# Index scores of a sparse attention as two full-array products over stacked high and low parts, with both slabs of index queries moved one step earlier

## The chip, the cores and the metric

The kernel is one program on one core of a Trainium2 chip. The metric is the time of one execution on the device in microseconds, the median of several runs. TensorE (PE) does the matrix products, ScalarE (ACT), VectorE (DVE) and GpSimd (POOL) work beside it, and SyncE's queue (SP) loads the weights. PEld is TensorE's load of the stationary operand.

## What is computed

Two transformer blocks over 512 tokens of width 1024 in float32. The first block begins with a projection of the normalised rows that yields queries, keys and values of three attentions; the change is in the first of these, where an index decides which keys each query sees:

```
s = jnp.einsum('bqhd,bkd->bqhk', iq_b, ik).astype(jnp.float32) * IDX_DIM ** -0.5
score = jnp.einsum('bqh,bqhk->bqk', iw_b, jax.nn.relu(s))
score = jnp.where(admissible[None], score, -jnp.inf)
_, idx = lax.top_k(score, k_sel)
```

There are 8 index heads of 64 numbers and one shared index key per token. Besides, the block has a stick-breaking attention, an attention over 256 memory rows, gates and a feed-forward layer; the second block has a chunked linear recurrence and a dilated attention.

## The kernel before

Every engine has its own instruction list, written by hand, and the engines wait for each other by semaphores. Matrices are split into a high part, rounded to the type that TensorE multiplies in one pass, and a low part, the rest. A full product is three: high by high, low by high, high by low. Weights come in slabs: SyncE loads one into `raw`, ScalarE rounds it into `w_hi` (`split_hi`, L1692), GpSimd subtracts for `w_lo` (L662, L682), TensorE multiplies into banks, and ScalarE and VectorE empty the banks. There are two buffers of each kind, so slabs alternate.

The change lies in the stage that computes the attention over the memory rows. It is a loop of 20 steps that each engine runs in its own order. In step n TensorE computes the memory logits of unit n (`mkT`, `cqT`, 16 units), transposes the probabilities of unit n-3 (L1031), multiplies those of unit n-4 with the values (`probT`, `mv`), then computes an index score if one is due, and last some products of slabs of the projection, which the table `BESIDE_C` spreads over the steps: an entry names a stage, a slab, its first step and the number of steps. `iq` 0 and 1 are the two slabs of index queries (four heads each), `aqk` 0 the first slab of queries of the sparse attention. A pair `b, k` of that table is three products of 512 columns. A step that holds two pairs has six such products.

Scores are due at `SCORE_STEPS` (6 to 11 and 14 to 19), twelve in all: `j` 0 to 11, for pairs of heads 0 to 3 and for token tiles 1 to 3, so 256, 384 and 512 keys wide in turn. One score covers two heads, one in rows 0 to 63 of the array, the other in rows 64 to 127, in two banks (2 and 3 for the first six, 0 and 1 for the rest). It waits until its slab of queries is emptied by ScalarE and VectorE, and until the relus of the score before have left its banks (`x_relu`).

ScalarE in step n: relus of the score of step n-1 (`index_relus`), the copy of the transposed probabilities of unit n-3, the exponents of unit n, and `beside`: when a slab had its last products in step n-1 it empties it, and when a slab had its first products in step n-1 it splits the next slab's weights. `index_queries` (L1859) empties a query slab into `iq_hi`. VectorE in step n: sums of the scores of step n-2 into `masks` (`index_sums`), the row minimum of the logits of unit n (L2444), on which ScalarE's exponents wait, the scaling of the probabilities of unit n-1, then its share of emptying: `index_queries_low` (L2415) subtracts the high parts from the banks into `iq_low` when ScalarE's copies are done.

Of the kernel before, what the change touches and what calls it, by code (L numbers as in the profile page):

```python
# [19 lines left out]
F32 = mybir.dt.float32  # L20
F32R = mybir.dt.float32r
ALU = mybir.AluOpType
ACT = mybir.ActivationFunctionType
# [3 lines left out]
P = 128  # L27
S = 512
# [133 lines left out]

BESIDE_C = [("iq", 0, 0, 5), ("iq", 1, 5, 8), ("aqk", 0, 13, 7)]
BESIDE_A = [("bqk", s, 8 * s, 8) for s in range(4)]
SCORE_STEPS = [6, 7, 8, 9, 10, 11, 14, 15, 16, 17, 18, 19]
IK_W = 72
# [23 lines left out]
def score_bank(j):  # L192

    return 2 if j < 6 else 0
# [32 lines left out]
def _program(nc, A, ctx):  # L227
# [3 lines left out]
    def place(name, kib, words, dtype=F32, parts=P):  # L231
        return nc.alloc_sbuf_tensor_at(name, [parts, words], dtype, offset=SB0 + int(kib * 1024))

    def arena(name, kib, words, dtype=F32, parts=P):
        return place(name, ARENA + kib, words, dtype, parts)

    def sem(name):
        return ctx.enter_context(nc.semaphore(name))
# [53 lines left out]
    cqT = arena("cqT", 0, 4 * S)  # L292
    yc_hi, yc_lo = arena("yc_hi", 0, 4 * S, F32R), arena("yc_lo", 8, 4 * S, F32R)
    mkT, mv = arena("mkT", 64, 4 * N_MEM), arena("mv", 68, 2 * HALF)
    iq_hi, iq_low = arena("iq_hi", 16, 4 * S, F32R), place("iq_low", 0, 4 * S, F32R)
    ik_hi, ik_low = arena("ik_hi", 24, S, F32R), place("ik_low", 8, S, F32R)
    relu = arena("relu", 74, 4 * S)
    iw_row = arena("iw_row", 26, S, parts=8)
    masks, work = arena("masks", 48, PACK), arena("work", 53, PACK)
# [119 lines left out]
    dl_gap, dl_factor = sem("dilated_gaps"), sem("dilated_factors")  # L419
    dp_norm, dp_tr, dp_copied, dp_pv = (sem(n) for n in ("dilated_scaled", "dilated_transposed", "dilated_copied", "dilated_outputs"))  # L420
    z_first, z_first_sig = sem("first_head_gate"), sem("first_head_gate_sigmoid")
    iq_lo = sem("first_index_query_lo")
    seam_lo, rows_made = sem("seam_slab_lo_piece"), sem("projected_rows_gained")
    first_lo = sem("first_slabs_lo")
    out_done = sem("out_done")
# [415 lines left out]
    def _(pe):  # L841
        def mm(out, lhsT, rhs, start, stop, **kw):
            return pe.matmul(out, lhsT, rhs, start=start, stop=stop, **kw)  # L843
# [208 lines left out]
        slot = wait_slab("ik", 0, 0, 0)  # L1052
# [9 lines left out]
        for step in range(16 + LAG_OUT):  # L1062
            if step < 16:
                h, t = divmod(step, 4)
                attn_logits(U_C + step, lambda u: mm(banks[:, 4 + u % 2, 0:N_MEM], cqT[:, h * S + t * P:h * S + (t + 1) * P],
                                                     mkT[:, h * N_MEM:(h + 1) * N_MEM], True, True))
            if 0 <= step - LAG_T < 16:
                u = step - LAG_T
                attn_transposes(U_C + u, prob[(U_C + u) % 4], 2)
            if step >= LAG_OUT:  # L1070
                u = step - LAG_OUT
                h, t = divmod(u, 4)
                pe.wait_ge(at_trc, U_C + u + 1)
                if u == 0:
                    pe.wait_ge(iw_made, 1)
                if t == 0 and h >= 1:
                    pe.wait_ge(at_lo, h)
                for m in range(2):
                    ins = mm(banks[:, 7, t * P:(t + 1) * P], mv[:, m * HALF + h * P:m * HALF + (h + 1) * P],
                             probT[(U_C + u) % 2][:, m * P:(m + 1) * P], m == 0, m == 1)  # L1080
                ins.then_inc(at_out, 1)
            if step == 1:
                pe.wait_ge(ev_v, EV_V["ik"] + 1)
                for t in range(NT):
                    ins = pe.transpose(banks[:, 7, 8 * t:8 * t + 8], iw_row[:, t * P:(t + 1) * P], const("ident")[0:8, 0:8])
                ins.then_inc(iw_T, 1)
            for j, pair, t in score_pairs(step):
                pe.wait_ge(ev_a, EV_A["iq"] + 1 + pair // 2)
                pe.wait_ge(ev_v, EV_V["iq"] + 1 + pair // 2)
                if j:  # L1090
                    pe.wait_ge(x_relu, 2 * j)
                for n, (queries, keys) in enumerate(((iq_low, ik_hi), (iq_hi, ik_low), (iq_hi, ik_hi))):
                    for b in range(2):
                        rows = slice(64 * b, 64 * b + 64)
                        ins = mm(banks[:, score_bank(j) + b, 0:(t + 1) * P], queries[rows, pair * S + t * P:pair * S + (t + 1) * P],
                                 keys[rows, 0:(t + 1) * P], n == 0, n == 2)
                        if n == 2:
                            ins.then_inc(x_mm, 1)
            if step == 13:
                pe.wait_ge(x_relu, 12)  # L1100
            products_beside(BESIDE_C, step)

# [563 lines left out]
    def _(act):  # L1666
# [189 lines left out]

        def index_queries(i, s, j, slot):
            for b in range(2):
                ins = act.activation(iq_hi[:, (2 * s + b) * S:(2 * s + b + 1) * S], banks[:, 2 * slot + b, :], ACT.Copy)  # L1859
            ins.then_inc(ev_a, 1)  # L1860

        def index_relus(step):
# [412 lines left out]
    def _(dve):  # L2275
# [133 lines left out]
            dve.tensor_tensor(ik_low[64:128, :], banks[0:64, 2 * slot, :], ik_hi[0:64, :].bitcast(F32), ALU.subtract).then_inc(ev_v, 1)  # L2409

        def index_queries_low(i, s, j, slot):
            dve.wait_ge(ev_a, EV_A["iq"] + s + 1)
            for b in range(2):
                c = slice((2 * s + b) * S, (2 * s + b + 1) * S)
                ins = dve.tensor_tensor(iq_low[:, c], banks[:, 2 * slot + b, :], iq_hi[:, c].bitcast(F32), ALU.subtract)  # L2415
            ins.then_inc(ev_v, 1)

        def score_row(t):
# [561 lines left out]
```

## Time and profile before

| | us |
|---|---|
| median of 3 runs (1526.5 to 1527.66) | 1526.58 |
| the profiled execution | 1525.8 |
| its span, first to last instruction | 1524.0 |
| TensorE busy | 1504.9 |
| VectorE busy | 707.8 |
| GpSimd busy | 679.0 |
| ScalarE busy | 605.0 |

Busy means that an instruction of the engine was at work; it does not say that the next could not have started, as TensorE's products overlap. The span is shorter than the execution by what lies before the first and behind the last instruction. The loop described above lies between about 67 and 131 us of the span.

### The profile page before, as it was taken

To read this page: it belongs to the slowest core of one execution; us is meant where nothing else is said; L and a number is where in the kernel's file an instruction comes from. 1 tells how busy PE (TensorE), PEld (TensorE's weight loads), DVE (VectorE), ACT (ScalarE), POOL (GpSimd) and SP (SyncE) were. 2 spreads that over 40 slices of the span, in tenths; PEclk is the share of its full clock that TensorE was granted. 3 is DMA by queue.
4 is the path that set the end of the run, shared out by engine and by line. 5 is a ranking of instruction groups with operands and counts; after the bars stand their busy time and mean duration, and the time that the engine had idled before them with its cause. 6 is when DMAs were issued, how large, how long until landed. Compare 5 with 4: busy or idle time off the path is not lost.

```text
span 1524.0 us, 19776 instructions
## 1 busy us (share of the span) xinstructions
PE 1504.9 (99%) x7608; PEld 1249.6 (82%) x7608; DVE 707.8 (46%) x1185; ACT 605.0 (40%) x925; POOL 679.0 (45%) x303
## 2 busy tenths in 40 slices
PE   8999999999999999999999999999999999999998
PEld 7777967977888888888888887888878888888887
DVE  4258866483324326565655004740026237355733
ACT  6353255673323325222221114522253543447552
POOL 6323465335555536343434343434442444445232
PEclk9999999999999999999999999999999999999999
DMA  7314213434433323433332224533421222332121
GB/s 250 104 56 131 91 56 91 108 80 125 138 84 103 124 83 97 111 83 110 83 110 83 111 83 60 111 98 97 134 73 62 84 84 88 102 110 102 52 90 56
DMA packets 152646, 148.42 MB, mean 97 GB/s; under 512 B 11088, under 2 KB 121680, under 8 KB 152444
## 3 DMA queue, kind: packets, MB, share of 16 engines
q1 hardware_dynamic: 147780, 139.24, 31.6%
q10 hardware_dynamic: 4792, 8.15, 1.6%
q8 instruction: 51, 0.84, 0.2%
q14 instruction: 23, 0.19, 0.0%
HBM read 137.87 MB, written 3.21 MB: 93 GB/s over the span
## 4 chain that ended last, share of the span: by engine, by line
PE 89%; issue 3%; DVE 2%; POOL 2%; ACT 2%; DMA 1%; ACTq 0%; SPq 0%; POOLq 0%; DVEq 0%
PE banks L843 86%; PE banks L872 2%; POOL w_lo L662 1%; PE banks L1031 1%; POOL w_lo L682 1%; DMA sq<-in_c_sq 1%; PE banks L1504 0%; ACT w_hi L1692 0%; DMA vec_rows<-in_norm_a 0%; ACT k L2179 0%; DVE sp_lo L2544 0%; DVE head_ms L2815 0%; ACT h_hi L1772 0%; POOL head_rs L806 0%; DVE banks L2810 0%
## 5 line engine op out<-in xcount | busy, mean ns | idle before, releaser
L662 POOL TENSOR_TENSOR w_lo<-raw,w_hi 128x2048 fp32r<-128x2048 f32 x103 | 476.7, 4629 | 578.5 <-ACT w_hi L1692 578.5
L843 PE MATMUL banks<-h_hi,w_hi 128*128 128x512 f32 (+1 forms) x904 | 348.0, 385 | 0.9 <-POOL w_lo L682 0.6
L843 PE MATMUL banks<-h_lo,w_hi 128*128 128x512 f32 (+1 forms) x904 | 341.4, 378 | 1.1 <-DVE h_lo L2349 1.1
L843 PE MATMUL banks<-h_hi,w_lo 128*128 128x512 f32 (+1 forms) x888 | 336.0, 378 | 0.0
L1692 ACT ACTIVATE w_hi<-raw 128x2048 fp32r<-128x2048 f32 (+2 forms) x123 | 233.2, 1896 | 206.4 <-PE banks L843 201.8
L843 PE MATMUL banks<-w_hi,h_hi 128*128 128x512 f32 (+1 forms) x544 | 199.7, 367 | 0.0
L843 PEld LDWEIGHTS banks<-h_hi,w_hi 128*128 128x128 f32 x904 | 169.8, 188 | 35.3 <-issue 3.6
L843 PE MATMUL banks<-w_hi,h_lo 128*128 128x512 f32 (+1 forms) x544 | 198.2, 364 | 0.0
L843 PE MATMUL banks<-w_lo,h_hi 128*128 128x512 f32 (+1 forms) x544 | 198.1, 364 | 0.0
L843 PEld LDWEIGHTS banks<-h_lo,w_hi 128*128 128x128 f32 x904 | 169.9, 188 | 31.0 <-DVE h_lo L2349 1.5
L843 PEld LDWEIGHTS banks<-h_hi,w_lo 128*128 128x128 f32 x888 | 166.6, 188 | 31.9
L682 POOL TENSOR_TENSOR w_lo<-raw,w_hi 128x512 fp32r<-128x512 f32 x88 | 119.0, 1375 | 130.5 <-ACT w_hi L1692 118.6
L843 PEld LDWEIGHTS banks<-w_hi,h_lo 128*128 128x128 f32 x544 | 102.5, 188 | 16.4
L843 PEld LDWEIGHTS banks<-w_hi,h_hi 128*128 128x128 f32 x544 | 102.6, 189 | 16.2 <-issue 0.6
L843 PEld LDWEIGHTS banks<-w_lo,h_hi 128*128 128x128 f32 x544 | 102.6, 189 | 16.0
L2648 DVE TENSOR_TENSOR f_lo<-ff_prod,f_hi 128x512 f32 x22 | 104.3, 4741 | 2.7
L2035 ACT ACTIVATE ff_sig<-banks 128x512 f32<-128x512 f32 x22 | 13.2, 599 | 175.8 <-PE banks L843 175.8
L843 PE MATMUL banks<-w_hi,f_lo 128*128 128x512 f32 x176 | 68.5, 389 | 0.0
L843 PE MATMUL banks<-w_hi,f_hi 128*128 128x512 f32 x176 | 68.5, 389 | 0.0
L843 PE MATMUL banks<-w_lo,f_hi 128*128 128x512 f32 x176 | 68.5, 389 | 0.0
L2331 DVE TENSOR_SCALAR meansq<-sumsq 128x1 f32<-128x1 f32 (+2 forms) x16 | 4.0, 250 | 135.0 <-ACT junk L2004 130.9
L1972 ACT ACTIVATE gate<-banks,col 128x512 f32<-128x512 f32 x23 | 15.8, 689 | 125.9 <-PE banks L843 125.9
(357 smaller groups left out, 2322.4 us busy)
## 6 DMA issues: line engine op xcount, KB each, us to landing
raw<-in_w_in SPq DMA_DIRECT2D x56, 512.0 KB, 3.8
raw<-in_w_ffn_in SPq DMA_DIRECT2D x44, 512.0 KB, 4.7
raw<-in_w_in_a SPq DMA_DIRECT2D x32, 512.0 KB, 5.7
raw<-in_w_ffn_out SPq DMA_DIRECT2D x22, 512.0 KB, 3.9
raw<-in_w_ple_gate SPq DMA_DIRECT2D x16, 512.0 KB, 4.5
raw<-in_w_in_b SPq DMA_DIRECT2D x16, 512.0 KB, 4.5
raw<-in_w_out SPq DMA_DIRECT2D x8, 512.0 KB, 3.6
raw<-in_w_out_a SPq DMA_DIRECT2D x8, 512.0 KB, 4.4
```

Of the source, the lines that this page charges most:

```text
L662: pool.tensor_tensor(slot_of(w_lo, slot), slot_of(raw, slot), slot_of(w_hi, slot).bitcast(F32), ALU.subtract).then_inc(lo_made, 1)
L682: ins = pool.tensor_tensor(w_lo[:, c], raw[:, c], w_hi[:, c].bitcast(F32), ALU.subtract)
L843: return pe.matmul(out, lhsT, rhs, start=start, stop=stop, **kw)
L872: ins = pe.transpose(banks[:, transposed_bank(name, k), t * P:(t + 1) * P], rows(t)[:, k * P:(k + 1) * P], const("ident"))
L1031: ins = pe.transpose(banks[:, 6, kt * P:(kt + 1) * P], src[:, kt * P:(kt + 1) * P], const("ident"))
L1692: act.activation(slot_of(w_hi, slot, words), slot_of(raw, slot, words), ACT.Copy).then_inc(hi_made, 1)
L1972: act.activation(gate[slot][:], banks[:, 2 * slot, :] if logits is None else logits, ACT.Sigmoid, bias=col[:, ds(V_BGATE + KD * (s % 3) + ...
L2035: act.activation(ff_sig[:], banks[:, 2 * slot, :], ACT.Sigmoid).then_inc(ev_a, 1)
L2331: dve.tensor_scalar(meansq[:, c], pieces[:, :, 0], EPS, None, ALU.add).then_inc(n_ms, 1)
L2648: dve.tensor_tensor(lo, ff_prod[:], hi.bitcast(F32), ALU.subtract).then_inc(lo_ffn, 1)
```

## The change

For each of the 8 heads one block of 128 rows, `iq_stack`, takes the place of `iq_hi` and `iq_low`: its high part lies in the 64 rows in which the projection leaves the head, its low part in the other 64. Keys stand twice, as `ik_hi` over all 128 rows and `ik_low` over all 128, as before. A head's score is then the product of its stack with `ik_low` and with `ik_hi`, each over 128 rows, two instructions for a head and four for a pair of heads, where there were six over 64 rows. The product of low part by low part, left out before, is now in the sum.

ScalarE writes the high parts head by head, in 64 rows each, and raises a new semaphore after the first two heads of a slab; VectorE writes the low parts into the other 64 rows, and may begin when that semaphore is up.

In `BESIDE_C` the first slab of queries takes four steps instead of five, and the second runs from step 4 to 11 instead of 5 to 12. Both are emptied one step sooner; step 12 holds no products. `aqk` 0 begins in step 13 as before. `iq_stack` and `ik_low` have new places in memory.

```diff
--- before.py
+++ after.py
@@ -162,7 +162,7 @@
-BESIDE_C = [("iq", 0, 0, 5), ("iq", 1, 5, 8), ("aqk", 0, 13, 7)]
+BESIDE_C = [("iq", 0, 0, 4), ("iq", 1, 4, 8), ("aqk", 0, 13, 7)]
 BESIDE_A = [("bqk", s, 8 * s, 8) for s in range(4)]
 SCORE_STEPS = [6, 7, 8, 9, 10, 11, 14, 15, 16, 17, 18, 19]
 IK_W = 72
@@ -292,8 +292,7 @@
     cqT = arena("cqT", 0, 4 * S)
     yc_hi, yc_lo = arena("yc_hi", 0, 4 * S, F32R), arena("yc_lo", 8, 4 * S, F32R)
     mkT, mv = arena("mkT", 64, 4 * N_MEM), arena("mv", 68, 2 * HALF)
-    iq_hi, iq_low = arena("iq_hi", 16, 4 * S, F32R), place("iq_low", 0, 4 * S, F32R)
-    ik_hi, ik_low = arena("ik_hi", 24, S, F32R), place("ik_low", 8, S, F32R)
+    iq_stack, ik_hi, ik_low = place("iq_stack", 0, 8 * S, F32R), arena("ik_hi", 24, S, F32R), arena("ik_low", 16, S, F32R)
     relu = arena("relu", 74, 4 * S)
     iw_row = arena("iw_row", 26, S, parts=8)
     masks, work = arena("masks", 48, PACK), arena("work", 53, PACK)
@@ -419,7 +418,7 @@
     dl_gap, dl_factor = sem("dilated_gaps"), sem("dilated_factors")
     dp_norm, dp_tr, dp_copied, dp_pv = (sem(n) for n in ("dilated_scaled", "dilated_transposed", "dilated_copied", "dilated_outputs"))
     z_first, z_first_sig = sem("first_head_gate"), sem("first_head_gate_sigmoid")
-    iq_lo = sem("first_index_query_lo")
+    iq_lo, iq_first_hi = sem("first_index_query_lo"), sem("index_queries_first_hi")
     seam_lo, rows_made = sem("seam_slab_lo_piece"), sem("projected_rows_gained")
     first_lo = sem("first_slabs_lo")
     out_done = sem("out_done")
@@ -1089,13 +1088,10 @@
                 pe.wait_ge(ev_v, EV_V["iq"] + 1 + pair // 2)
                 if j:
                     pe.wait_ge(x_relu, 2 * j)
-                for n, (queries, keys) in enumerate(((iq_low, ik_hi), (iq_hi, ik_low), (iq_hi, ik_hi))):
-                    for b in range(2):
-                        rows = slice(64 * b, 64 * b + 64)
-                        ins = mm(banks[:, score_bank(j) + b, 0:(t + 1) * P], queries[rows, pair * S + t * P:pair * S + (t + 1) * P],
-                                 keys[rows, 0:(t + 1) * P], n == 0, n == 2)
-                        if n == 2:
-                            ins.then_inc(x_mm, 1)
+                for b in range(2):
+                    queries = iq_stack[:, (2 * pair + b) * S + t * P:(2 * pair + b) * S + (t + 1) * P]
+                    mm(banks[:, score_bank(j) + b, 0:(t + 1) * P], queries, ik_low[:, 0:(t + 1) * P], True, False)
+                    mm(banks[:, score_bank(j) + b, 0:(t + 1) * P], queries, ik_hi[:, 0:(t + 1) * P], False, True).then_inc(x_mm, 1)
             if step == 13:
                 pe.wait_ge(x_relu, 12)
             products_beside(BESIDE_C, step)
@@ -1856,7 +1852,11 @@
 
         def index_queries(i, s, j, slot):
             for b in range(2):
-                ins = act.activation(iq_hi[:, (2 * s + b) * S:(2 * s + b + 1) * S], banks[:, 2 * slot + b, :], ACT.Copy)
+                for r in range(2):
+                    h, rows = 4 * s + 2 * b + r, slice(64 * r, 64 * r + 64)
+                    ins = act.activation(iq_stack[rows, h * S:(h + 1) * S], banks[rows, 2 * slot + b, :], ACT.Copy)
+                if b == 0:
+                    ins.then_inc(iq_first_hi, 1)
             ins.then_inc(ev_a, 1)
 
         def index_relus(step):
@@ -2409,10 +2409,13 @@
             dve.tensor_tensor(ik_low[64:128, :], banks[0:64, 2 * slot, :], ik_hi[0:64, :].bitcast(F32), ALU.subtract).then_inc(ev_v, 1)
 
         def index_queries_low(i, s, j, slot):
-            dve.wait_ge(ev_a, EV_A["iq"] + s + 1)
+            dve.wait_ge(iq_first_hi, s + 1)
             for b in range(2):
-                c = slice((2 * s + b) * S, (2 * s + b + 1) * S)
-                ins = dve.tensor_tensor(iq_low[:, c], banks[:, 2 * slot + b, :], iq_hi[:, c].bitcast(F32), ALU.subtract)
+                if b:
+                    dve.wait_ge(ev_a, EV_A["iq"] + s + 1)
+                for r in range(2):
+                    c, rows, other = slice((4 * s + 2 * b + r) * S, (4 * s + 2 * b + r + 1) * S), slice(64 * r, 64 * r + 64), slice(64 - 64 * r, 128 - 64 * r)
+                    ins = dve.tensor_tensor(iq_stack[other, c], banks[rows, 2 * slot + b, :], iq_stack[rows, c].bitcast(F32), ALU.subtract)
             ins.then_inc(ev_v, 1)
 
         def score_row(t):
```

On TensorE, the first score stands in step 6 behind the transpositions and the products of probabilities and values. Before:

```order
L843 MATMUL banks<-mkT,cqT 128x256
L1031 MATMUL banks<-sq,prob_125 128x128 x2
L843 MATMUL banks<-probT_126,mv 128x128 x2
L843 MATMUL banks<-ik_hi,iq_low 128x256 x2
L843 MATMUL banks<-ik_low,iq_hi 128x256 x2
L843 MATMUL banks<-ik_hi,iq_hi 128x256 x2
L843 MATMUL banks<-h_hi,w_hi 128x512
```

With the change the pairs over 64 rows (x2 is the two heads) are gone, and each head has two products over the whole array:

```order
L842 MATMUL banks<-mkT,cqT 128x256
L1030 MATMUL banks<-sq,prob_124 128x128 x2
L842 MATMUL banks<-probT_125,mv 128x128 x2
L842 MATMUL banks<-ik_low,iq_stack 128x256
L842 MATMUL banks<-ik_hi,iq_stack 128x256
L842 MATMUL banks<-ik_low,iq_stack 128x256
L842 MATMUL banks<-ik_hi,iq_stack 128x256
L842 MATMUL banks<-h_hi,w_hi 128x512
```

The place among the other work is the same; the form and the number differ. On ScalarE, around the emptying of the second slab of queries (`iq_hi`, and `iq_stack` in the change; `probT` are copies of transposed probabilities, `prob` exponents, `w_hi` the split of weights, `relu` belongs to the seventh score), before:

```order
L1792 ACTIVATE probT_126<-banks 128x256
L1785 ACTIVATE prob_123,total<-prob_123,negmax 128x256
L1859 ACTIVATE iq_hi<-banks 128x512 x2
L1792 ACTIVATE probT_127<-banks 128x256
L1785 ACTIVATE prob_124,total<-prob_124,negmax 128x256
L1692 ACTIVATE w_hi<-raw 128x2048
L1870 ACTIVATE relu<-banks 128x256 x2
L1792 ACTIVATE probT_126<-banks 128x256
```

And with the change:

```order
L1788 ACTIVATE probT_126<-banks 128x256
L1781 ACTIVATE prob_121,total<-prob_121,negmax 128x256
L1857 ACTIVATE iq_stack<-banks 64x512 x4
L1788 ACTIVATE probT_125<-banks 128x256
L1781 ACTIVATE prob_122,total<-prob_122,negmax 128x256
L1788 ACTIVATE probT_126<-banks 128x256
L1781 ACTIVATE prob_123,total<-prob_123,negmax 128x256
L1688 ACTIVATE w_hi<-raw 128x2048
L1870 ACTIVATE relu<-banks 128x256 x2
L1788 ACTIVATE probT_125<-banks 128x256
```

The emptying has moved up by one copy and one exponent, which now stand between it and the split of weights. On VectorE at the same place (`masks` are sums of a score, `prob,negmax` minima, `iq_low` and `iq_stack` low parts of queries), before:

```order
L2433 SCALAR_TENSOR_TENSOR masks<-relu,iw,masks 128x512 x2
L2444 TENSOR_SCALAR prob_123,negmax<-banks 128x256
L2363 RECIPROCAL inverse<-total 128x1
L2364 TENSOR_SCALAR prob_122<-prob_122,inverse 128x256
L2415 TENSOR_TENSOR iq_low<-banks,iq_hi 128x512 x2
L2444 TENSOR_SCALAR prob_124,negmax<-banks 128x256
L2363 RECIPROCAL inverse<-total 128x1
```

And with the change:

```order
L2447 TENSOR_SCALAR prob_121,negmax<-banks 128x256
L2363 RECIPROCAL inverse<-total 128x1
L2364 TENSOR_SCALAR prob_124<-prob_124,inverse 128x256
L2418 TENSOR_TENSOR iq_stack<-banks,iq_stack 64x512 x4
L2436 SCALAR_TENSOR_TENSOR masks<-relu,iw,masks 128x512 x2
L2447 TENSOR_SCALAR prob_122,negmax<-banks 128x256
L2363 RECIPROCAL inverse<-total 128x1
L2364 TENSOR_SCALAR prob_121<-prob_121,inverse 128x256
L2447 TENSOR_SCALAR prob_123,negmax<-banks 128x256
```

The low parts now stand ahead of the sums of the sixth score (512 wide) and of the minimum behind them, where they stood behind both.

## Rows read from the trace of the kernel before

**Rows 1.** The page, engines: busy us (share of the span) and instructions.
```profile
PE 1504.9 (99%) x7608; PEld 1249.6 (82%) x7608; DVE 707.8 (46%) x1185; ACT 605.0 (40%) x925; POOL 679.0 (45%) x303
```
**Rows 2.** Timeline of TensorE, first two scores: start, us, instruction, [idle before].
```profile
86.44 0.39 PE L843 MATMUL banks<-ik_hi,iq_low 64*128 64x256 f32 x2 [0.48 <-DVE iq_low L2415]
...
89.76 0.44 PE L843 MATMUL banks<-ik_hi,iq_low 64*128 64x384 f32 x2
```
**Rows 3.** Timeline of TensorE, the transpositions that open five steps running.
```profile
95.98 0.38 PE L1031 MATMUL banks<-sq,prob 128*128 128x128 f32 x2
...
99.22 0.38 PE L1031 MATMUL banks<-sq,prob 128*128 128x128 f32 x2
...
102.62 0.38 PE L1031 MATMUL banks<-sq,prob 128*128 128x128 f32 x2
...
106.20 0.38 PE L1031 MATMUL banks<-sq,prob 128*128 128x128 f32 x2
...
108.68 0.38 PE L1031 MATMUL banks<-sq,prob 128*128 128x128 f32 x2
```
**Rows 4.** Timeline of TensorE, one 512-wide score and products behind it.
```profile
103.38 0.50 PE L843 MATMUL banks<-ik_hi,iq_low 64*128 64x512 f32 x2
103.72 0.40 PE L843 MATMUL banks<-ik_low,iq_hi 64*128 64x512 f32 x2
...
104.61 0.39 PE L843 MATMUL banks<-h_lo,w_hi 128*128 128x512 f32 x1
104.84 0.39 PE L843 MATMUL banks<-h_hi,w_lo 128*128 128x512 f32 x1
```
**Rows 5.** Timeline of TensorE, 256-wide products over 128 rows, back to back.
```profile
163.40 0.28 PE L843 MATMUL banks<-w_lo,h_hi 128*128 128x256 f32 x1
163.52 0.28 PE L843 MATMUL banks<-w_hi,h_lo 128*128 128x256 f32 x1
```
**Rows 6.** Timeline of ScalarE, copies of index keys and of the first query slab.
```profile
67.77 0.59 ACT L1854 ACTIVATE ik_hi<-banks 64x512 fp32r<-64x512 f32 x1 [2.94 <-PE banks L843]
68.37 0.59 ACT L1855 ACTIVATE ik_hi<-banks 64x512 fp32r<-64x512 f32 x1
...
83.83 1.07 ACT L1859 ACTIVATE iq_hi<-banks 128x512 fp32r<-128x512 f32 x2
```
**Rows 7.** Timeline of VectorE, low parts of keys and queries, sums of a score.
```profile
68.99 0.68 DVE L2408 TENSOR_TENSOR ik_low<-banks,ik_hi 64x512 fp32r<-64x512 f32 x1 [0.54 <-ACT ik_hi L1855]
69.69 0.68 DVE L2409 TENSOR_TENSOR ik_low<-banks,ik_hi 64x512 fp32r<-64x512 f32 x1
...
85.01 1.29 DVE L2415 TENSOR_TENSOR iq_low<-banks,iq_hi 128x512 fp32r<-128x512 f32 x2 [1.27 <-ACT iq_hi L1859]
...
107.21 1.60 DVE L2433 SCALAR_TENSOR_TENSOR masks<-relu,iw,masks 128x512 f32<-128x512 f32 x2
```
**Rows 8.** Timeline of ScalarE, the relus of the first score.
```profile
88.98 0.63 ACT L1870 ACTIVATE relu<-banks 128x256 f32<-128x256 f32 x2
```
**Rows 9.** Timeline of ScalarE, emptying the second slab of queries and what follows.
```profile
109.10 0.38 ACT L1792 ACTIVATE probT<-banks 128x256 f32<-128x256 f32 x1 [1.61 <-PE banks L1031]
109.38 0.50 ACT L1785 ACTIVATE prob<-prob,negmax 128x256 f32<-128x256 f32 x1
...
109.87 1.07 ACT L1859 ACTIVATE iq_hi<-banks 128x512 fp32r<-128x512 f32 x2
...
113.22 1.90 ACT L1692 ACTIVATE w_hi<-raw 128x2048 fp32r<-128x2048 f32 x1
115.02 0.64 ACT L1870 ACTIVATE relu<-banks 128x256 f32<-128x256 f32 x2
```
**Rows 10.** Timeline of TensorE, start of steps 13 and 15, the eighth score.
```profile
108.25 0.59 PE L843 MATMUL banks<-mkT,cqT 128*128 128x256 f32 x2
...
114.64 0.60 PE L843 MATMUL banks<-mkT,cqT 128*128 128x256 f32 x2
...
115.84 0.44 PE L843 MATMUL banks<-ik_hi,iq_low 64*128 64x384 f32 x2
```

## The prediction

> **What bounds the kernel now.** I began with the page's table of engine busy time. TensorE is at work for 99% of the span [rows 1], so whatever changes the length of its instruction stream, or makes it wait, reaches the end nearly one for one. Next I read the timeline of TensorE around the scores. It has one wait that the scores cause: 0.48 us ahead of the first one, for the low parts of the first slab of index queries [rows 2]. Then I read where that engine's steps begin, for the price of a score in place [rows 3], then inside one score and inside the products beside it [rows 4, 5], and last ScalarE and VectorE where they empty a slab of queries [rows 6 to 10]. The reader is to see there that each score already stands directly behind its releaser in two places, so that a chain made longer on ScalarE or VectorE becomes a wait of TensorE.
>
> **The products.** Steps that hold six products and no score take 2.48 us (106.20 to 108.68). With a 256-wide score a step takes 3.24, with 384 it takes 3.40, with 512 it takes 3.58 [rows 3]. So a score costs 0.76, 0.92 and 1.10 us in place today. The new score is four products over all 128 rows. Such products follow each other every 0.12 us at 256 columns [rows 5] and every 0.23 at 512 [rows 4]; for 384 no row of this form stands here, and I take the middle, 0.175. Four of each make 0.48, 0.70 and 0.92, so the savings are 0.28, 0.22 and 0.18 us, 0.68 for one set of three. There are four sets: **-2.7 us**. The other end: the first product behind a change of form follows 0.34 us before the next (103.38 to 103.72) where 0.23 is normal, 0.11 more. If all twelve new scores paid that on top, 1.3 us of the saving would go, which leaves -1.4. I take -2.7, since such a first step is also in the six-product steps that I subtract.
>
> This saving is odd at first sight. The two 64-row halves of a score do run side by side today: each pair of 512-wide products takes the time slot of one or a little more [rows 4]. By that alone three slots would become four and the score would get dearer. What speaks against it is the length of the steps: three slots of 0.12, 0.175 and 0.23 make 0.36, 0.53 and 0.69, and the measured cost is 0.40 us above it in each of the three widths. It is a fixed sum for each visit to the 64-row form, and it goes when the form goes. The Trainium skill has both halves of this: TensorEngine Tiling (Array Packing), section Key Properties, says that tiles work independently and that a change of tiling mode drains the engine, and its section Theoretical Speedup promises up to 2x for a contraction of 64. By the speedup alone the twelve scores would cost 2.1 us more; by the measured steps they cost 2.7 less.
>
> **Emptying a slab of queries.** ScalarE now writes four pieces of 64 rows instead of two of 128, and VectorE four low parts instead of two. A piece does not get cheaper with its rows: 64x512 takes 0.59 us on ScalarE, and of two 128x512 the second starts 0.48 after the first [rows 6]; on VectorE it is 0.68 to 0.70 for 64 rows and 0.61 from one to the next for 128 [rows 7]. Today it takes 2.47 us from the first copy to the last low part (83.83 to 86.30). Now VectorE may start behind two of the copies: one copy's pitch, 0.59, the hop of 0.11 us from ScalarE to VectorE (85.01 less the copies' end at 84.90), three pitches of VectorE and 0.68. With the 64-row pitches (0.60 and 0.70) that is 4.08 us, 1.61 more; with the 128-row ones (0.48 and 0.61) it is 3.69, 1.22 more. I take 1.61: the rows with 64 partitions, which also write to the other half of the partitions, are the nearest.
>
> **The first slab, one step sooner.** Call T the start on TensorE of the step in which the slab is emptied. ScalarE's copies begin at T+1.62 (108.25 to 109.87 at the second slab) [rows 9, 10]. The first score now comes two steps of 2.48 later and 1.20 into the third (114.64 to 115.84) [rows 10], at T+6.16. Low parts are ready at T+1.62+4.08+0.14=T+5.84 (0.14 is 86.44 less 86.30) [rows 2, 7]. So the wait of [rows 2] goes: **-0.48 us**. But the second score needs the relus of the first, and on ScalarE these stand behind the split of the next weights. They end at 89.61 and the second score starts at 89.76 [rows 2, 8], so that chain has no slack today: 5.93 us from 83.83. It grows by 1.61 and by one copy and one exponent, which the split, now a step earlier, has behind it in the queue and ahead of the relus: 0.28 and 0.49 [rows 9]. That makes 8.31. TensorE comes to the second score 3.32 less 0.28 after the first, at T+9.20, which is 7.58 after the copies begin. A new wait of **0.73 us** (0.34 with the short pitches).
>
> **The second slab, one step sooner.** It is now emptied in a step in which TensorE has no products left (the first slab of the next stage still begins in step 13): 2.48 less six times 0.23, 1.10 us. From the next step to the eighth score it is 7.59 us today (108.25 to 115.84) [rows 10], 7.31 with one cheaper score, so TensorE is there at T+8.41. The chain to it today: copies at 109.87, the eighth score at 115.84, 5.97 us, again with no slack, as the relus ahead of it end at 115.66 [rows 9]. What is longer: 1.61 for the emptying. On VectorE the sums of the sixth score, 1.60 us [rows 7], now stand behind the low parts and ahead of the next minimum, on which ScalarE's exponent waits. On ScalarE that exponent and one more copy now stand ahead of the split and the relus, 0.77. Together 9.95, so the score can start at T+11.57: a new wait of **3.16 us**, part of which will show ahead of the seventh score and of a transposition (2.77 with the short pitches). Queued behind the waiting exponent are that split of 1.90 us and the relus, and for these TensorE waits.
>
> **Sum.** -2.72 - 0.48 + 0.73 + 3.16 = +0.7 us; with the short pitches -0.1. The profiled execution took 1525.8 us (its span 1524.0 and 1.8 around it), 0.8 below the median of 1526.58; its own time would become 1526.5, the median **1527.3**. Later work keeps its order, and ScalarE and VectorE have caught up two scores later. The new keys' place in memory and one more semaphore are free: neither adds an instruction to TensorE, on which all the others wait.
>
> **Rivals.**
> A, the waits mostly don't come, since the chains are shorter than added up here. Then -2.72 and -0.48 stay: 1523.4 at best. For it: VectorE's pieces are independent and may overlap as 128-row pieces do. Against it: even those pitches leave 3.1 us of wait. It decides when the second chain is 3 us shorter than 9.95. In between lie times of 1524 to 1526.
> B, slower: full-array products lose the side-by-side running and nothing is saved. A score then pays four slots and the 0.40 as well: 0.53 more for three widths, +2.1 in place of -2.7, so +5.5 us and 1532.1; from +3.1 us the step would be one that can be measured. For it: pairs do run side by side. Against it: the fixed 0.40 in three widths. The Trainium skill's speedup for short contractions, named above, is this rival's rule.
> C, sooner isn't sooner: the first score still waits 0.48 us, because four copies and four low parts are on the way. +0.5 on the sum, 1527.8, inside the forecast.
>
> **Chances.** 0.2% is 3 us, about what a measurement of this kernel can tell from no change. Forecast (C in it): 0.72, from 1525.5 to 1529. A: 0.19, of which 0.1 below 1523.5. B or another wait behind the emptying: 0.09. So faster 0.1, same 0.81, slower 0.09. The upper bound takes the small saving: -1.4 - 0.48 + 0.73 + 3.16 = +2.0, 1528.6; the lower one is A's best. Range 1523.8 to 1529.0.
>
> **What will show it.** Right: a 512-wide score step near 3.40 us, 256 near 2.96; no wait before the first score; waits of TensorE for relus of 0.3 to 0.9 us before the second score and of 2 to 3 us before the eighth; ScalarE idle some 3.5 us for a minimum just ahead of that; 64-row pieces at 0.60 and 0.70. Wrong: no wait at the eighth score (A), or score steps as long as today (B).

## The result and the profile after

The changed kernel took 1530.11 us (median of 12 runs, 1529.23 to 1532.52), the kernel before 1526.85 beside it (12 runs, 1526.15 to 1528.75). The ratio is 1.0022, with a 95% interval of 1.0014 to 1.0029: slower by 0.22%, 3.3 us. The prediction gave 1527.3 and a range to 1529.0; the time lies above it.

The profiled execution of the changed kernel took 1530.76 us, its span 1529.0. The loop over the memory rows, from its first product of logits to the first product of the next slab, ran from 69.30 to 135.36 us, 66.06; before, from 67.57 to 130.60, 63.03. So +3.03 us lies inside the loop. (That the loop begins 1.73 later in this execution is not put down to the change: 1.09 of it is one wait for a load at the start of the program, which is 2.22 here and 1.13 before, and the other profiled executions below, of kernels with and without the stacks, begin it anywhere from 68.0 to 69.1.)

First what the prediction had looked for. TensorE's timeline after, the transpositions that open four steps running, answers to [rows 3]:

```profile
95.51 0.38 PE L1030 MATMUL banks<-sq,prob 128*128 128x128 f32 x2
...
98.92 0.38 PE L1030 MATMUL banks<-sq,prob 128*128 128x128 f32 x2
...
101.88 0.38 PE L1030 MATMUL banks<-sq,prob 128*128 128x128 f32 x2
...
105.07 0.38 PE L1030 MATMUL banks<-sq,prob 128*128 128x128 f32 x2
```

The steps with a score of 512, 256 and 384 take 3.41, 2.96 and 3.19 us, where they took 3.58, 3.24 and 3.40. The stacks save 0.17, 0.28 and 0.21 us a score, 0.66 a set, 2.64 in all.

ScalarE after, where it empties the second slab and what comes behind, answers to [rows 9]:

```profile
109.71 2.40 ACT L1857 ACTIVATE iq_stack<-banks 64x512 fp32r<-64x512 f32 x4
112.14 0.39 ACT L1788 ACTIVATE probT<-banks 128x256 f32<-128x256 f32 x1
115.92 0.51 ACT L1781 ACTIVATE prob<-prob,negmax 128x256 f32<-128x256 f32 x1 [3.40 <-DVE prob L2447]
...
117.23 1.90 ACT L1688 ACTIVATE w_hi<-raw 128x2048 fp32r<-128x2048 f32 x1
119.03 0.64 ACT L1870 ACTIVATE relu<-banks 128x256 f32<-128x256 f32 x2
```

Four pieces last 2.40 us, 0.60 each, as 64-row pieces were costed. ScalarE then stands idle for 3.40 us until VectorE has the row minimum, and the split of 1.90 us lies ahead of the relus. VectorE in that time has the low parts, the sums of the sixth score, and only then the minimum:

```profile
110.99 2.79 DVE L2418 TENSOR_TENSOR iq_stack<-banks,iq_stack 64x512 fp32r<-64x512 f32 x4 [1.36 <-ACT iq_stack L1857]
113.81 1.61 DVE L2436 SCALAR_TENSOR_TENSOR masks<-relu,iw,masks 128x512 f32<-128x512 f32 x2
115.45 0.42 DVE L2447 TENSOR_SCALAR_CACHE_REDUCE prob<-banks 128x256 f32<-128x256 f32 x1
```

TensorE after, at the first two scores and around the seventh and eighth, answers to [rows 2, 10]:

```profile
88.82 0.36 PE L842 MATMUL banks<-ik_low,iq_stack 128*128 128x256 f32 x1
...
91.86 0.41 PE L1030 MATMUL banks<-sq,prob 128*128 128x128 f32 x2 [0.52 <-ACT probT L1788]
...
92.89 0.41 PE L842 MATMUL banks<-ik_low,iq_stack 128*128 128x384 f32 x1 [0.18 <-ACT relu L1870]
...
113.88 0.36 PE L842 MATMUL banks<-ik_low,iq_stack 128*128 128x256 f32 x1 [0.31 <-issue]
...
116.93 0.41 PE L1030 MATMUL banks<-sq,prob 128*128 128x128 f32 x2 [0.29 <-ACT probT L1788]
117.18 0.61 PE L842 MATMUL banks<-probT,mv 128*128 128x128 f32 x4
119.81 0.47 PE L842 MATMUL banks<-ik_low,iq_stack 128*128 128x384 f32 x1 [2.02 <-ACT relu L1870]
120.08 0.52 PE L842 MATMUL banks<-ik_hi,iq_stack 128*128 128x384 f32 x1
...
121.04 0.63 PE L842 MATMUL banks<-h_hi,w_hi 128*128 128x512 f32 x1
121.46 0.63 PE L842 MATMUL banks<-h_lo,w_hi 128*128 128x512 f32 x1
...
123.53 0.38 PE L1030 MATMUL banks<-sq,prob 128*128 128x128 f32 x2
```

The wait ahead of the first score is gone, the waits at the second and the eighth have come. But look behind the eighth score: its 384-wide products start 0.32 us apart, where those of the second score start 0.18 apart (93.14 to 93.32), and the 512-wide ones behind it 0.42, where they are 0.23 apart elsewhere [rows 4]. The windows of that stretch (length; busy time and count of PE, PEld, DVE, ACT, POOL; granted clock; DMA) say why:

```profile
116.00:118.00 2.00, 1.49 (x8) 0.93 (x8) 1.89 (x9) 2.00 (x6) 0.00 (x0) 1.00 0.03 8
118.00:120.00 2.00, 0.19 (x1) 0.22 (x2) 0.00 (x0) 2.00 (x5) 0.80 (x1) 1.00 0.00 0
120.00:122.00 2.00, 2.00 (x7) 1.81 (x7) 1.05 (x2) 1.64 (x5) 2.00 (x3) 0.51 0.00 0
122.00:124.00 2.00, 2.00 (x10) 1.57 (x9) 1.86 (x4) 0.20 (x2) 2.00 (x2) 0.64 0.00 0
124.00:126.00 2.00, 2.00 (x12) 1.70 (x11) 1.90 (x4) 1.01 (x3) 0.59 (x1) 1.00 0.08 11
```

The same view of before, at its eighth score:

```profile
116.00:118.00 2.00, 2.00 (x12) 1.50 (x13) 1.68 (x3) 1.66 (x5) 2.00 (x3) 1.00 0.00 0
```

In the change TensorE is at work for 0.19 of 2.00 us (118 to 120), and then the granted clock is 0.51 and 0.64: the lower level, 1.2 GHz, for most of four microseconds. Before the change no wait in this loop was longer than 0.48 us. A busy share of 2.00 in those two windows would have hidden it; the clock's column and the distance of products show it.

### The profile page after: what moved, and what is told of

Read it like the earlier page. It is cut to its first block, busy times and chain, and to the rows that moved or that the text cites. A ratio compares the mean times of both kernels' runs of the same rounds, so it can differ in the third digit from the quotient of the medians.

```text
span 1529.0 us, 19736 instructions
## 1 busy us (share of the span) xinstructions
PE 1505.8 (98%) x7584; PEld 1253.0 (82%) x7584; DVE 710.7 (46%) x1189; ACT 609.0 (40%) x929; POOL 679.1 (44%) x303
## 4 chain that ended last, share of the span: by engine, by line
PE 88%; issue 3%; DVE 3%; ACT 2%; POOL 2%; DMA 1%; ACTq 0%; SPq 0%; POOLq 0%; DVEq 0%
PE banks L842 85%; PE banks L871 2%; POOL w_lo L661 1%; PE banks L1030 1%; DMA sq<-in_c_sq 1%; POOL w_lo L681 1%; PE banks L1500 0%; ACT w_hi L1688 0%; DMA vec_rows<-in_norm_a 0%; DVE sp_lo L2547 0%; ACT k L2179 0%; DVE head_ms L2818 0%; ACT h_hi L1768 0%; DVE sp_hi L2545 0%; DVE stick_a L2533 0%
```

## The experiments

Theory K: the waits are as forecast in kind, and the longest of them lowers TensorE's clock, which costs some 1.6 us that no term of the sum had. Rival R: the clock's fall is not what costs. In the first expectations it says that the products behind the wait are slow because of what else runs then, in the later ones that the waits alone explain the time. In the table, loop is from the first product of logits to the first of the next slab in the profiled execution; the last column is the ratio to the runs of before on the same chip, with its interval.

| kernel | loop, us | length | against before | median, us | ratio |
|---|---|---|---|---|---|
| before | 67.57 to 130.60 | 63.03 | | 1526.85 | |
| the change | 69.30 to 135.36 | 66.06 | +3.03 | 1530.11 | 1.0022 (1.0014 to 1.0029) |
| stacks, old steps | 68.71 to 134.69 | 65.98 | +2.95 | 1529.67 | 1.0017 (1.0008 to 1.0026) |
| old products, new steps | 68.16 to 131.72 | 63.56 | +0.53 | 1527.27 | 1.0004 (0.9995 to 1.0013) |
| 8 filler products | 68.01 to 132.47 | 64.46 | +1.43 | 1528.10 | 1.0009 (1.0000 to 1.0018) |
| 2 filler products | 68.65 to 133.14 | 64.49 | +1.46 | 1528.38 | 1.0013 (1.0004 to 1.0022) |
| split later | 68.24 to 131.97 | 63.73 | +0.70 | 1527.37 | 1.0004 (0.9995 to 1.0013) |
| sums first | 69.07 to 132.24 | 63.17 | +0.14 | 1527.16 | 1.0001 (0.9992 to 1.0010) |
| splits in gaps | 68.54 to 131.81 | 63.27 | +0.24 | 1527.39 | 1.0004 (0.9995 to 1.0013) |
| sums first, splits in gaps | 68.86 to 130.40 | 61.54 | -1.49 | 1525.84 | 0.9991 (0.9982 to 1.0000) |
| the same, old products | 68.41 to 130.80 | 62.39 | -0.64 | 1526.28 | 0.9996 (0.9987 to 1.0005) |
| products from step 12 | 68.77 to 132.54 | 63.77 | +0.74 | 1528.88 | 1.0015 (1.0006 to 1.0024) |
| sums first, splits in gaps, products from step 12 | 68.32 to 129.21 | 60.89 | -2.14 | 1524.44 | 0.9987 (0.9978 to 0.9996) |

Except for products from step 12 (told below) the loop's change and the ratio's part of 1526.8 us agree within 0.6 us in every row.

**Filler products**, the change with eight products ahead of the eighth score, written to a bank that nothing reads any more:

```diff
+            if step == 15:
+                pe.wait_ge(at_neg, U_C + 15)
+                for _ in range(8):
+                    mm(banks[:, 4, :], h_hi[:, 0:P], h_hi[:, 0:S], True, True)
             for j, pair, t in score_pairs(step):
```

> The changed kernel with eight extra products of 512 columns in step 15, ahead of the eighth score, into a bank that nobody reads (h_hi by h_hi; their result is not used). Eight at 0.23 us are 1.84 us, less than the 2.27 us for which TensorE stands there, so they end before the relus that the score waits for. Theory K, the granted clock: TensorE falls to its lower clock behind that wait because it did nothing in it, and 1.6 us are lost in the ten products that follow. Then with the extra products the clock stays at 1.00, the six products behind the eighth score take 1.4 us instead of 2.5, and the median is about 1528.5. Rival R, the products behind the wait are slow because of what else runs then (GpSimd's low parts of weights, relus, sums): the extra products change nothing and the median stays at 1530.1.

TensorE's timeline of this kernel:

```profile
116.22 2.09 PE L842 MATMUL banks<-h_hi 128*128 128x512 f32 x8
118.49 0.41 PE L842 MATMUL banks<-ik_low,iq_stack 128*128 128x384 f32 x1 [0.17 <-ACT relu L1874]
```

and its windows:

```profile
118.00:120.00 2.00, 1.83 (x10) 1.41 (x9) 0.38 (x1) 2.00 (x8) 2.00 (x2) 1.00 0.00 0
120.00:122.00 2.00, 2.00 (x13) 1.70 (x12) 1.90 (x3) 0.73 (x2) 2.00 (x3) 1.00 0.00 0
```

The eighth score still starts when its relus are done, the waits of 0.52, 0.18, 0.31 and 0.29 us are as in the change, and only the clock differs. The loop is 66.06 - 64.46 = 1.60 us shorter, and the median 2.0 lower. Useless work on TensorE made the changed kernel faster. K holds, and R falls in both its readings: the waits and the other engines' work are the same.

**Two fillers** instead of eight.

```diff
-                for _ in range(8):
+                for _ in range(2):
```

> The changed kernel with two idle-time products of 512 columns ahead of the eighth score instead of the eight of the earlier run (their result is overwritten, the kernel's own work is complete). They fill some 0.5 us of the 2.27 us, so that an unbroken gap of about 1.7 us is left, between those that left the clock at 1.00 (up to 1.4 us) and those behind which it fell (2.1 us and more). Theory K with the length of the unbroken gap deciding: either 1528.1 us as with eight (clock 1.00), or 1530.1 us as with none (clock 0.5 behind it); no time in between. Rival V (the clock's fall hangs on the idle share of a longer stretch, to which two products add little): the clock falls as with none.

The timeline, then the window behind:

```profile
116.87 0.71 PE L842 MATMUL banks<-h_hi 128*128 128x512 f32 x2
119.13 0.41 PE L842 MATMUL banks<-ik_low,iq_stack 128*128 128x384 f32 x1 [1.56 <-ACT relu L1874]
```

```profile
120.00:122.00 2.00, 2.00 (x14) 1.69 (x13) 1.63 (x3) 1.28 (x4) 2.00 (x2) 1.00 0.00 0
```

With a wait of 1.56 us left the clock stayed at 1.00, and the loop is as long as with eight fillers. Eight of the 11 runs took 1527.85 to 1528.81, as K gave for a clock that stays; three took 1529.42 to 1529.77, near what it gave for one that falls, but of these only one has a lower mean clock than the rest (0.998; the other two 0.999 and 1.000), so what made them longer is open. V, by which two products change nothing, falls.

**The halves of the change.** Stacks with the old table of steps, and the old products with the new table:

```diff
-BESIDE_C = [("iq", 0, 0, 4), ("iq", 1, 4, 8), ("aqk", 0, 13, 7)]
+BESIDE_C = [("iq", 0, 0, 5), ("iq", 1, 5, 8), ("aqk", 0, 13, 7)]
```

> One part of the change alone: the stacks with two full-array products a score, and the table of steps as before (first slab over five steps, second from step 5 to 12). The products save 2.6 us. The wait before the first score grows from 0.48 to about 2.1 us, as emptying takes 1.61 longer and nothing is moved up; the seventh score waits 1.6 to 1.9, the second and the eighth 0.5 each. Sum about +1.7, median 1528.5 under the theory that the ledger of waits is right and that no wait brings the clock down; with the lower clock behind the first score's wait 1.6 more, about 1530. Rival (the stacks are what saves, and the moved steps are what costs): 1524.2.

> The other part alone: the six 64-row products and two-piece emptying as before, and the new table of steps. The first wait of 0.48 us goes. The eighth score waits because VectorE's sums of the sixth score and ScalarE's exponent and copy now stand in its chain, 2.37 us more against 1.10 of an empty step: about 1.3 to 1.8 us. Sum +0.8 to +1.3, median about 1527.9, with the clock at 1.00 throughout or, if the wait is enough to bring it down, 1529.5. Rival (sooner is free): 1526.4.

Stacks alone put the long wait at the first score. Timeline and windows of stacks with the old steps:

```profile
89.20 0.35 PE L842 MATMUL banks<-ik_low,iq_stack 128*128 128x256 f32 x1 [2.10 <-DVE iq_stack L2418]
```

```profile
87.00:89.00 2.00, 0.10 (x1) 0.00 (x0) 1.97 (x3) 0.76 (x2) 0.00 (x0) 1.00 0.00 0
89.00:91.00 2.00, 1.80 (x7) 1.59 (x8) 1.01 (x5) 1.44 (x3) 0.00 (x0) 0.68 0.00 0
91.00:93.00 2.00, 2.00 (x6) 1.56 (x5) 0.00 (x0) 1.50 (x3) 0.96 (x1) 0.50 0.00 0
```

The time of 1529.67 is near the 1530 that was given for a clock that falls, and the rival's 1524.2 is out: stacks with the old steps are no faster than before. The new table takes the wait away from the first score and moves the long one to the eighth. Here too the clock falls behind the wait of 2.10, and not behind a second one of 1.39 at the seventh score. Three of the 11 runs took only 1527.77 to 1527.90, with a mean clock of 0.999 or 1.000, so the fall need not come in every execution. The old products with the new table have one wait, at full clock:

```profile
116.98 0.44 PE L843 MATMUL banks<-ik_hi,iq_low 64*128 64x384 f32 x2 [1.10 <-ACT relu L1870]
```

It is shorter than the 1.3 to 1.8 us expected, and the median, 1527.27, cannot be told from that of before. The loop is 0.53 us longer; with the 0.64 that the first score no longer waits (below) that makes 1.17 us of new waits by the table alone. With stacks the chain there is longer, and its wait comes into the range of 2 us.

**Split later**: the split that stood ahead of the eighth score's relus moved behind step 15.

```diff
-            for stage, s in slabs_begun(slabs, step):
+            late = {('aqk', 0): 15}
+            for stage, s in [x for x in slabs_begun(slabs, step) if x not in late] + [x for x, n in late.items() if n == step and slabs is BESIDE_C]:
```

> The changed kernel with one of ScalarE's instructions moved: the split of the weights of the second slab of the next stage (1.90 us) goes from step 14, where it stands ahead of the relus of the seventh score, to the end of step 15. Same work, same counts. My ledger of the wait: the chain to the eighth score gets 1.8 us shorter, so the wait of 2.27 us there becomes about 0.5. Theory K (the clock falls only behind the long wait): 1.8 and 1.6 us come back, median about 1526.7. Rival R (slow products have another cause): 1.8 come back, 1528.3. If the wait has another releaser than the relus: no change, 1530.1.

```profile
116.91 0.41 PE L842 MATMUL banks<-ik_low,iq_stack 128*128 128x384 f32 x1 [0.22 <-ACT relu L1871]
...
120.72 0.47 PE L842 MATMUL banks<-ik_low,iq_stack 128*128 128x512 f32 x1 [0.79 <-ACT relu L1871]
```

The eighth score waits 0.22 at full clock, but the split now delays the relus that free the ninth score's banks: 1527.37, between the two expectations, nearer to K's.

**Sums first**: VectorE's sums of the sixth score ahead of the low parts.

```diff
-            index_sums(step - 2)
+            if step != 13:
+                index_sums(step - 2)
...
+            if step == 12:
+                index_sums(11)
             beside(BESIDE_C, step, empty_c)
```

> The changed kernel, with VectorE's two sums of the sixth score moved ahead of the second slab's low parts, where VectorE waits anyway; nothing is left out. Theory K (the kernel is slower because a gap of 2.27 us ahead of the eighth score lowers TensorE's clock, and that costs 1.6 us more than the gap): the sums took 1.60 us in the chain that ends with the row minimum, some 0.25 us of it free, so the chain ends 1.35 us sooner, the gap falls to about 0.9 us, the clock stays at 1.00 behind it, and the time falls by 1.35 + 1.6 = 2.95 us, to about 1527.2 us. Rival R (the waits alone, the clock's fall costs nothing at the end): 1.35 us less, 1528.8 us.

```profile
118.25 0.41 PE L842 MATMUL banks<-ik_low,iq_stack 128*128 128x384 f32 x1 [1.21 <-ACT relu L1870]
```

```profile
118.00:120.00 2.00, 1.75 (x9) 1.61 (x10) 0.61 (x2) 2.00 (x7) 2.00 (x2) 1.00 0.00 0
```

The eighth score waits 1.21 instead of 2.02, the clock is 1.00 behind it, and the loop is 2.89 shorter where K gave 2.95; 1527.16 us. R's 1528.8 is out.

**Splits in the gaps** in which ScalarE waits for minima:

```diff
-            for stage, s in slabs_begun(slabs, step):
-                split_hi(0, stage, s)
+            for stage, s in slabs_begun(slabs, step):
+                if slabs is not BESIDE_C or s == 0 and stage == "iq":
+                    split_hi(0, stage, s)
...
                 copy_probs(u, probT[u % 2], N_MEM)
+            if step == 5:
+                split_hi(0, "iq", 1)
+            if step == 13:
+                split_hi(0, "aqk", 0)
```

> The changed kernel, with ScalarE's splits of weights of 1.90 us in steps 5 and 13 put between the copy of the probabilities and the exponent, where ScalarE stood idle for 1.77 and 3.40 us, instead of behind the exponent; nothing is left out. Theory K: the second score's waits (0.52 + 0.18 us) go but for some 0.1, the eighth score's relus no longer stand behind the split, its wait falls from 2.02 us to about 0.3, and the clock stays at 1.00 (1.6 us): 0.6 + 1.7 + 1.6 = 3.9 us less, 1526.2 us. Rival R (waits alone): 2.3 us less, 1527.8 us. Rival S (what takes the split's place on the chain is the row minimum on VectorE): the eighth score still waits about 1 us, 1526.9 us with the clock at 1.00.

```profile
115.38 0.70 PE L842 MATMUL banks<-mkT,cqT 128*128 128x256 f32 x2 [0.82 <-DVE prob L2452]
116.38 0.41 PE L1030 MATMUL banks<-sq,prob 128*128 128x128 f32 x2 [0.30 <-ACT probT L1788]
...
117.80 0.41 PE L842 MATMUL banks<-ik_low,iq_stack 128*128 128x384 f32 x1 [0.57 <-ACT relu L1871]
```

These rows of its TensorE timeline are S: the split is out of the chain and VectorE's row minimum, late behind the sums, takes its place, ahead of the logits. The wait is broken into pieces, and the clock stays in the profiled execution. The time, 1527.39, lies between S (1526.9) and R (1527.8), so it is the rows that decide for S, not the time. Part of the excess over S shows on VectorE and GpSimd:

```profile
112.41 2.45 DVE L2441 SCALAR_TENSOR_TENSOR masks<-relu,iw,masks 128x512 f32<-128x512 f32 x2
112.99 5.57 POOL L681 TENSOR_TENSOR w_lo<-raw,w_hi 128x512 fp32r<-128x512 f32 x4 [19.39 <-ACT w_hi L1688]
```

The earlier split brings GpSimd's subtractions beside the sums, which take 2.45 us here and 1.61 in the change, where GpSimd begins at 119.20, long behind them. So the minimum comes 0.84 later than the move alone explains. That the one slows the other is read from these two traces; no run tested it alone.

**Both edits.**

> The two edits together, the sums first and both splits in ScalarE's gaps; nothing is left out. Theory K: the waits of the seventh score's region (0.56 + 0.14 + 0.56 us) shrink by about 1 us too, because the row minimum comes 1.35 us sooner: 1526.2 - 1.0 = 1525.2 us, below both kernels. Rival T (the seventh score waits for its low parts, not for the sums, which lie beside it): no more than the splits alone, 1526.2 us.

The logits and the transposition no longer wait; 0.50 is left ahead of the seventh score and 0.23 ahead of the eighth.

```profile
112.98 0.36 PE L842 MATMUL banks<-ik_low,iq_stack 128*128 128x256 f32 x1 [0.50 <-issue]
116.41 0.41 PE L842 MATMUL banks<-ik_low,iq_stack 128*128 128x384 f32 x1 [0.23 <-ACT relu L1871]
```

1525.84 lies between the times that K and T gave, but against the splits alone it is 1.55 us lower, where K gave 1.0 and T nothing: as a whole T falls. On the seventh score T is right: VectorE's low parts end at 112.88, 0.10 before it, and its wait has grown from 0.31 to 0.50. What went are the waits at the logits and the transposition, and 0.34 at the eighth score.

**Both edits, old products.**

> The kernel before with the new table of steps, the sums first and both splits in the gaps, but the six old products a score: what the form of the products is worth where no wait covers it. Theory K: each set of three scores takes 0.66 us more than with stacks, 2.64 us in all, less the some 0.8 us by which the two slabs' old low parts are shorter where a score waits for them: 1.8 to 2.6 us over the kernel with stacks of the same call. Rival B (stacks save nothing, since each half-array pair lay side by side): the same time or up to 0.8 us less.

Here TensorE waits for nothing in the loop. The stacks are ahead by 0.85 us of loop (62.39 - 61.54) and 0.44 of the medians: less than the 1.8 to 2.6 that K gave. By the loop B's sign is wrong; the intervals of the two ratios overlap. Each score is cheaper as measured, but 1.7 us of the 2.64 are still paid in waits: the second score comes 3.44 after the first where the step alone is 2.96 (0.48), and from the sixth to the eighth it is 104.56 to 116.41, 11.85 us, where four steps without waits make 10.65 (1.20).

**Products from step 12**, first with no other edit to the change:

```diff
-BESIDE_C = [("iq", 0, 0, 4), ("iq", 1, 4, 8), ("aqk", 0, 13, 7)]
+BESIDE_C = [("iq", 0, 0, 4), ("iq", 1, 4, 8), ("aqk", 0, 12, 8)]
...
-            if step == 13:
+            if step == 12:
                 pe.wait_ge(x_relu, 12)
```

> The changed kernel with the first aqk slab's products from step 12 on and no other edit; nothing is left out. TensorE reaches the region of the seventh and eighth scores 1.37 us later, less one product of 0.228 us in each of steps 13 and 14, while ScalarE's and VectorE's chain is as long as before, so the waits there together shrink by about 0.9 us and the gap ahead of the eighth score falls from 2.27 to about 1.5 us. Theory K: gaps of 1.4 us and less left the clock at 1.00 and those of 2.1 us and more did not; if it stays, 0.9 + 1.6 us less, 1527.6 us; if it falls, 1529.2 us.

```profile
118.18 0.41 PE L1030 MATMUL banks<-sq,prob 128*128 128x128 f32 x2 [2.09 <-ACT probT L1788]
...
119.21 0.41 PE L842 MATMUL banks<-ik_low,iq_stack 128*128 128x384 f32 x1 [0.18 <-ACT relu L1870]
```

What is left of the region's waits comes in one piece, and not at the score: the next split is due a step sooner with the slab, and ScalarE does it ahead of the copy that the transposition waits for. I had not followed that split. In the profiled execution (1527.95) the clock stayed at 1.00 behind these 2.09 us:

```profile
118.00:120.00 2.00, 1.64 (x11) 1.51 (x12) 0.67 (x2) 2.00 (x9) 2.00 (x2) 1.00 0.00 0
```

Of the 11 runs, the three with a mean clock of 0.999 or 1.000 took 1527.15 to 1527.95, the eight with 0.998 took 1528.71 to 1530.32: it seems that the same wait lowers the clock in some executions and not in others.

**All three edits.**

> The kernel with stacks, the sums first and both splits in the gaps, and the first aqk slab's 48 products spread over steps 12 to 19 instead of 13 to 19; nothing is left out. Step 12 gets six products of 0.228 us, 1.37 us of work ahead of the seventh score, where TensorE still waited some 0.75 us; each later step gets one product less. Theory K (what is left are waits that work can cover): the seventh score's wait goes, 0.5 to 0.8 us less than without this edit (1525.84 us in the call before), about 1525.1 us. Rival U (the cover that steps 13 to 15 lose brings the wait back at the transposition or at the eighth score): the same time within 0.3 us.

TensorE's timeline has two waits left in the loop:

```profile
91.28 0.41 PE L842 MATMUL banks<-ik_low,iq_stack 128*128 128x384 f32 x1 [0.26 <-ACT relu L1871]
...
115.87 0.41 PE L842 MATMUL banks<-ik_low,iq_stack 128*128 128x384 f32 x1 [0.27 <-ACT relu L1871]
```

1524.44 us, ratio 0.9987 (0.9978 to 0.9996): faster than both kernels, by 0.13% and 0.35%. U falls: the loop is 0.65 shorter than without the third edit, as K gave (0.5 to 0.8). So the stacks and the earlier table are worth something once the chain that they lengthen is out of TensorE's way.

## Why the prediction was wrong

The terms, as the prediction put them, and what the loop shows:

| step of the sum | predicted | measured | from |
|---|---|---|---|
| twelve scores as stacks | -2.72 | -2.64 | four times 0.66, the steps above |
| the first score's wait | -0.48 | -0.64 | the loop of both edits with old products, which has no wait, against before; 0.08 of it lay ahead of the second score |
| the second score's wait | +0.73 | +1.11 | 88.82 to 92.89, 4.07, less a step of 2.96 |
| sixth to eighth score | +3.16 | +3.51 | 105.65 to 119.81, 14.16, less 10.65 |
| TensorE's clock | none | +1.60 | the change less eight fillers |
| sum | +0.7 | +2.94 | the loop: +3.03 |

The 10.65 is a step of 3.41, one without products of 1.10, one with nine products of 3.18 (108.44 to 111.62 with old products) and one of 2.96.

**The step that failed is the sum.** It took the price of every instruction on TensorE as constant, and so put what the clock does at nothing without a reason, while it placed the longest wait of the loop in front of them. The term of 3.16 us was found, its place and its releaser too, and 2.27 us of it came in one piece (from 117.54 to 119.81; the four products at 117.18 take 0.36, as at 115.86 with eight fillers). What follows a wait like that was not in the rows of before, and the text had no bound for it: 1.60 us by the loop. Without this term the time is that of the eight fillers, 1528.10, inside the range.

**Two waits were sized too small, by 0.38 and 0.35 us.** Second score: from the first copy 84.46 to 92.89 the chain is 8.43 (8.31 forecast), but TensorE was there after 7.32, not 7.58. Eighth: 109.71 to 119.81 is 10.10 (9.95 forecast), TensorE there after 6.59, not 6.79. The larger part is that TensorE comes sooner: the prediction took 1.20 us from a step's start to its score from the old form [rows 10], and with stacks it is 1.02 (104.63 to 105.65), so part of the saving lies ahead of the score and turns into wait. The distance of the first two scores, 3.32 less 0.28, held another 0.08 of wait; without it a step is 2.96. The chains themselves were 0.12 and 0.15 too short. The wait that the profile prints is smaller than the time lost (0.52 + 0.18 against 1.11), since products overlap: a 512-wide one shows 0.39 and the next follows after 0.23.

**Right** were the savings, and with them that the fixed cost of a visit to the 64-row form goes when the form goes, which rival B denied; the 64-row pieces at 0.60 and 0.70; the first wait's end; ScalarE's idle 3.40 for a forecast of 3.5; and the wait of 2 to 3 us for relus. The second score's wait was forecast for relus, 0.3 to 0.9, and shows as 0.52 for the copy of probabilities at the transposition and 0.18 for relus. A, that the waits don't come, and C, that the first one stays, did not happen. The Trainium skill's TensorEngine Tiling (Array Packing), section Key Properties, names the drain at a change of tiling mode; the steps agree, at some 0.4 us a visit: behind the products of probabilities and values the 64-row score starts after 0.54 us (102.84 to 103.38 before), the stacked one after 0.36 (102.10 to 102.46).

## What to carry to other kernels

A forecast wait of TensorE is not always paid with its own length; where a sum puts some 2 us in one piece, as here, add what the products behind it cost at half clock, and look whether the chain can be cut or the wait broken up. An emptying moved sooner is worth nothing by itself: follow what then stands ahead of the next minimum and of the next relus in the other engines' queues (sums, splits), and move those into the gaps that the change opens. A ledger of one stage, each term with its measured size, showed to 0.1 us what was missing; the total could not have.

## What the hardware showed that was not expected

Behind TensorE's waits of 2.02 us (the change) and 2.10 (stacks, old steps) the granted clock fell to 0.51 and 0.50, and 1.6 us were lost in the first case. Behind 1.10, 1.39 and 1.56 it stayed at 1.00 in the profiled executions, and behind 2.09 (products from step 12) it stayed in the profiled one, though the mean clock of eight others suggests that it fell there; the three shortest runs of stacks with old steps point the same way. So a wait of some 2 us can lower the clock and need not; what decides was not settled. The Trainium skill, TensorE: Matmul & The Clock Gate, section Why this matters for your kernels, names idle stretches between bursts of products as what lowers the clock; the rows agree, though the waits here are shorter than the gaps that the section warns of, and the measurement decides. Eight products whose result nobody reads kept the clock at 1.00, for 2.0 us of median.
